# Layer norms ended in three passes, with a root on ScalarE, four weight rests on GpSimd and a last store in three pieces

## The chip, the cores and the metric

The kernel runs on the 8 cores of one Trainium2 chip, one program on all of them. Four cores (0, 2, 4, 6) carry a quarter of the prompt each, core 5 carries the sample stream, and the other three run the same program on zeros. The metric is the time on the device in microseconds (us) of the slowest core. Engines are named as in the profile: PE is TensorE, PEld its weight loads, DVE VectorE, ACT ScalarE, POOL GpSimd, SP SyncE, which here only issues DMAs.

## What is computed

One step of a two-layer encoder. Layer 0 mixes tokens by a Mamba-2 state-space block, layer 1 by a chunked gated MLP; each is followed by a squared-ReLU MLP, and each of the four sub-layers ends in a layer norm. Cut to what the change touches:

```python
def layer_norm(x, g, b):
    mu = jnp.mean(xf, axis=-1, keepdims=True)
    var = jnp.mean(jnp.square(xf - mu), axis=-1, keepdims=True)
    return ((xf - mu) * lax.rsqrt(var + LN_EPS) * g + b)
...
        x = layer_norm(DN_ALPHA * x + mix, ln1_g[i], ln1_b[i])
        x = layer_norm(DN_ALPHA * x + sq_relu_ffn(x, ffn_w1[i], ffn_w2[i]), ln2_g[i], ln2_b[i])
```

Every product is float32. The kernel makes it of three products of a faster format: a number is split into a rounded part (hi) and its rest (lo), and hi x hi, lo x hi and hi x lo are summed. So each weight tile is first rounded by ACT and its rest is then taken by DVE.

## The kernel before, in words

**The weight stream.** All weights are cut into 240 units of 128 x 1024 float32 (512 KB), read from HBM once, in the order of use. SP issues one DMA per unit (line 287) into a ring of 16 slots (`wraw`); from unit 65 (`WIDER`) on, 7 more slots (`wider`) are used, where the input lay. For a unit, ACT waits for its landing and for a free one of five work slots and writes `wh` (line 884, up to four units ahead of PE); DVE writes `wl`, the rest (line 1088); PE multiplies. The DMA that reuses a slot of the ring waits for the rest of the unit that lay in it: unit 64 waits for the rest of unit 48, a unit from 72 on for that of the unit 23 before it.

**The stages.** Units 0 to 47 belong to 8 groups of the state-space block (6 units each; PE lines 480, 517, 533, with small products between). Then come 16 units of the output projection (48 to 63), norm 0, 64 units of MLP (64 to 127), norm 1, 48 units of the gated MLP (128 to 175), norm 2, 64 units of MLP (176 to 239), norm 3 and the store of `y`. PE's products on units 48 to 239 are line 551.

**Before a norm.** `last_units` holds back the last three units of a stage (`HELD`): first their columns 0 to 511 go into one PSUM bank, then their columns 512 to 1023 into the next, so that the norm's first half can start while PE does the second. `norm_rows` (line 743) then spreads gain and shift over the partitions with four products of one row, and repeats one of them as a filler (`WARM_NORM`, 10 before norms 0 and 2, 8 before norm 1, none before norm 3).

**A norm** (`layer_norm`, DVE). Residual of one half (line 1307), its statistics (1309), the same for the other half, aggregate (1311), variance plus epsilon (1313). POOL raises that to the power -1/2 (line 445) while DVE centres and scales the first half (1320); `finish` multiplies by `rstd` and adds the shift (1330). PE transposes the finished columns (762), ACT rounds them (1019), DVE takes the rest. In norm 3 each half is centred, finished and stored by one DMA (line 318).

**POOL** otherwise makes decay masks, carried states (line 403, 410) and one inverse root per group (417, 419). After group 7 it has the last of these, the last state, two stores, and four roots for the norms.

## Time and profile before

| | us |
|---|---|
| runs shown | 537.38 and 538.34, median 537.86 |
| the profiled execution | 537.15 |
| its span on the slowest cores (1 and 7) | 535.1 |
| its span on the other cores | 532.7 to 533.6 |
| PE, DVE, ACT, POOL busy on core 7 | 519.4, 469.4, 373.0, 101.5 |

The span runs from a core's first to its last instruction; 2.0 us of the profiled execution lie around it, and the profiled execution itself is 0.7 us under the median. Times of instructions are counted from the span's start, on core 7 if nothing else is said. A PE shown as busy is a PE with products under way, not one at its peak.

### The profile page before, as it was taken

To read this page: it belongs to the slowest core of one execution; us is meant where nothing else is said; L and a number is where in the kernel's file an instruction comes from. 1 tells how busy PE (TensorE), PEld (TensorE's weight loads), DVE (VectorE), ACT (ScalarE), POOL (GpSimd) and SP (SyncE) were. 2 spreads that over 40 slices of the span, in tenths; PEclk is the share of its full clock that TensorE was granted. 3 is DMA by queue.
4 is the path that set the end of the run, shared out by engine and by line. 5 is a ranking of instruction groups with operands and counts; after the bars stand their busy time and mean duration, and the time that the engine had idled before them with its cause. 6 is when DMAs were issued, how large, how long until landed. Compare 5 with 4: busy or idle time off the path is not lost.

```text
span 535.1 us, 7417 instructions; the slowest of 8 cores (532.7 to 535.1 us)
## 1 busy us (share of the span) xinstructions
PE 519.4 (97%) x2576; PEld 433.4 (81%) x2576; DVE 469.4 (88%) x666; ACT 373.0 (70%) x493; POOL 101.5 (19%) x144
## 2 busy tenths in 40 slices
PE   6999999999999999899999999999999999999994
PEld 5788889898989898877788888878778878888883
DVE  3698969797979797999999898989999989989886
ACT  4595656565667566766498888849767749988871
POOL 1084643434343434220010000000100000000000
PEclk9999999999999999999999999999999999999998
DMA  7699944444444444189999999999999999999991
GB/s 224 205 327 334 284 160 128 128 125 132 137 121 130 127 122 134 51 250 308 323 327 311 329 338 299 338 338 317 327 337 302 327 341 329 314 337 334 319 299 40
DMA packets 38468, 133.18 MB, mean 249 GB/s; under 512 B 5232, under 2 KB 5488, under 8 KB 38368
## 3 DMA queue, kind: packets, MB, share of 16 engines
q1 hardware_dynamic: 37552, 130.04, 76.2%
q0 software_dynamic: 880, 2.67, 2.5%
q8 instruction: 21, 0.34, 0.3%
q14 instruction: 15, 0.12, 0.1%
HBM read 130.55 MB, written 2.15 MB: 248 GB/s over the span
## 4 chain that ended last, share of the span: by engine, by line
PE 73%; DVE 13%; DMA 9%; ACT 1%; issue 1%; POOL 1%; SPq 0%; DVEq 0%; ACTq 0%; POOLq 0%
PE ps L551 32%; PE ps L480 22%; DVE wl L1088 8%; DMA wraw<-wstream 8%; PE ps L533 4%; PE ps L517 3%; PE ps L680 2%; DMA xr<-x 1%; PE ps L743 1%; DVE acc L1132 1%; PE ps L657 1%; PE ps L693 1%; POOL mv L395 1%; PE ps L773 1%; PE ps L831 1%
## 5 line engine op out<-in xcount | busy, mean ns | idle before, releaser
L1088 DVE TENSOR_TENSOR wl<-wraw,wh 128x1024 fp32r<-128x1024 f32 x183 | 218.9, 1230 | 9.5 <-ACT wh L884 7.1
L884 ACT ACTIVATE wh<-wraw 128x1024 fp32r<-128x1024 f32 x183 | 189.2, 1063 | 29.9 <-PE ps L551 22.6
L480 PE MATMUL ps<-xs,wh 128*128 128x512 f32 x384 | 94.1, 394 | 2.1 <-DVE xs L1099 2.1
L480 PEld LDWEIGHTS ps<-xs,wh 128*128 128x128 f32 x384 | 70.9, 188 | 17.9 <-issue 1.7
L1088 DVE TENSOR_TENSOR wl<-wider,wh 128x1024 fp32r<-128x1024 f32 x56 | 66.3, 1219 | 6.0 <-ACT wh L884 4.3
L884 ACT ACTIVATE wh<-wider 128x1024 fp32r<-128x1024 f32 x56 | 57.3, 1062 | 12.8 <-PE ps L551 11.2
L1132 DVE SCALAR_TENSOR_TENSOR acc<-raw,conv_w,acc 128x512 f32<-128x512 f32 (+1 forms) x96 | 62.9, 655 | 3.0 <-ACT acc L914 0.4
L551 PE MATMUL ps<-wl,kh 128*128 128x512 f32 x192 | 62.0, 393 | 2.3 <-DVE wl L1088 2.3
L551 PE MATMUL ps<-wh,kh 128*128 128x512 f32 x192 | 62.1, 393 | 0.0
L551 PE MATMUL ps<-wh,kl 128*128 128x512 f32 x192 | 61.3, 390 | 0.0
L551 PE MATMUL ps<-wh,nh 128*128 128x512 f32 x192 | 60.3, 397 | 0.6 <-ACT nh L1019 0.6
L551 PE MATMUL ps<-wl,nh 128*128 128x512 f32 x192 | 59.6, 392 | 0.0
L551 PE MATMUL ps<-wh,nl 128*128 128x512 f32 x192 | 59.0, 391 | 0.0
L480 PE MATMUL ps<-xs,wl 128*128 128x512 f32 x192 | 48.6, 389 | 0.0
L551 PEld LDWEIGHTS ps<-wl,kh 128*128 128x128 f32 x192 | 35.9, 188 | 12.3 <-DVE wl L1088 5.0
L445 POOL TENSOR_TENSOR rstd<-dev,minus_half 128x1 f32<-128x1 f32 x4 | 2.2, 554 | 223.4 <-DVE dev L1313 223.4
L551 PEld LDWEIGHTS ps<-wl,nh 128*128 128x128 f32 x192 | 35.8, 188 | 8.5 <-DVE wl L1088 1.0
L551 PEld LDWEIGHTS ps<-wh,kl 128*128 128x128 f32 x192 | 36.0, 188 | 7.6
L480 PEld LDWEIGHTS ps<-xs,wl 128*128 128x128 f32 x192 | 36.0, 188 | 7.5
L551 PEld LDWEIGHTS ps<-wh,nl 128*128 128x128 f32 x192 | 35.8, 188 | 7.5
L551 PEld LDWEIGHTS ps<-wh,kh 128*128 128x128 f32 x192 | 35.6, 188 | 6.8
L551 PEld LDWEIGHTS ps<-wh,nh 128*128 128x128 f32 x192 | 34.9, 188 | 7.5 <-issue 1.1
(170 smaller groups left out, 659.6 us busy)
## 6 DMA issues: line engine op xcount, KB each, us to landing
wraw<-wstream SPq DMA_DIRECT2D x184, 512.0 KB, 19.0
wider<-wstream SPq DMA_DIRECT2D x56, 512.0 KB, 18.8
xr<-x SPq DMA_DIRECT2D x8, 256.0 KB, 7.8
h<-ssm_in POOLq DMA_DIRECT2D x8, 128.0 KB, 5.3
out_ssm_out<-hf POOLq DMA_DIRECT2D x8, 128.0 KB, 4.1
xtok<-x_tok SPq DMA_DIRECT2D x1, 512.0 KB, 6.7
wst<-w_spatial SPq DMA_DIRECT2D x1, 512.0 KB, 13.3
out_v_rows<-v POOLq DMA_DIRECT2D x1, 512.0 KB, 7.7
```

What stands on the lines that cost most here:

```text
L395: last = pool.tensor_scalar(m.mv[:, part, e], m.upto[:, :], da[:, h:h + 1], None, ALU.mult)
L480: return mm(m.ps[:, b, :], w[:, s, k * P:(k + 1) * P], x[:, k, :], start=first, stop=last)
L517: last = mm(m.ps[:, b, 0:2 * CT].rearrange("p (a t) -> p a t", a=2), w[:, u % SLOTS, at], m.xs[:, :, k, T - CT:T], start=(k, n) == (0, 0), ...
L533: last = mm(m.ps[:, b, 0:GW], own(x, 4 * half + i), w[:, u % SLOTS, i * GW:(i + 1) * GW], start=(half, n, i) == (0, 0, 0), stop=(half, n, ...
L551: last = mm(m.ps[:, bank + h, :], x, w[:, s, bank_cols(h)], start=k == 0 and part == "hh" and not add, stop=k == kn - 1 and part == "hl")
L657: last = pe.transpose(m.ps[:, 2 + half, at:at + P], a[:, 1 + j, c * P:(c + 1) * P], m.ident[:, :])
L680: mm(m.ps[:, 6, 0:GW], m.btok[:, c], m.xw[:, c], start=c == 0, stop=c == NCH - 2)
L693: last = mm(m.ps[:, 7, e * HD:(e + 1) * HD], m.dec[:, e], m.xdt[:, e * HD:(e + 1) * HD], start=True, stop=True)
L743: return mm(m.ps[:, bank, :], m.sel[0:ROWS_K, r:r + 1].to_broadcast([ROWS_K, P]), m.rows[0:ROWS_K, :], start=True, stop=alone)
L884: f(m.wh[:, u % SLOTS], m.wraw[slot_of(u)], ACT.Copy).then_inc(S["w_hi"], 1)
L1088: tt(m.wl[:, u % SLOTS], m.wraw[slot_of(u)], m.wh[:, u % SLOTS], ALU.subtract).then_inc(S["w_lo"], 1)
L1132: stt(a, r[:, t0 + k:T + k], w[:, k:k + 1], a, ALU.mult, ALU.add).then_inc(S["conv_tap"], 1)
```

## The change

`last_units` runs three passes over the held units: columns 0 to 511, columns 512 to 767, and columns 768 to 1023 into a PSUM bank of their own (`apart_bank`), which DVE adds to the residual afterwards. Norm 3 holds four units instead of three. Statistics are taken in quarters. The root is taken by ACT (`Sqrt`, with epsilon as bias), whose table is loaded ahead of norm 0 and again ahead of norm 2, and DVE inverts it (`reciprocal`) after the first centring; POOL's power is gone from the norms. The first centring of norms 0 to 2 covers 256 columns instead of 512. Fillers fall from 10 to 7 (8 to 5 before norm 1). The rests of units 50, 65, 129 and 177 go from DVE to POOL (`POOL_RESTS`); SP and PE wait for them by a semaphore of their own. In norm 3, POOL does columns 768 to 1023 from copies of gain and shift that ACT makes, and `y` is stored in pieces of 512, 256 and 256 columns.

```diff
-WARM_START, WARM_NORM = 14, 10
-HELD = 3
+WARM_START, WARM_NORM = 14, 7
+def held(n):
+    return 4 if n == 3 else 3
...
+POOL_RESTS = (U_OUT + 2, U_FFN0 + 1, U_V + 1, U_FFN1 + 1)
 def rest_split(S, u):
-    return S["w_lo"], u + 1
+    if u in POOL_RESTS:
+        return S["w_lo_pool"], POOL_RESTS.index(u) + 1
+    return S["w_lo"], u + 1 - sum(v < u for v in POOL_RESTS)
...
+LAST_PIECES = ((0, 4), (4, 6), (6, 8))
+def apart_bank(n):
+    return 1 if n else 6
```

POOL's program; the first of its rests stands between the root of group 6 and the last state:

```diff
     invert_rms(GROUPS - 2)
+    def weight_lo(u):
+        pool.wait_ge(S["w_hi"], u + 1)
+        pool.tensor_tensor(m.wl[:, u % SLOTS], m.wraw[slot_of(u)], m.wh[:, u % SLOTS], ALU.subtract).then_inc(S["w_lo_pool"], 1)
+    pool.wait_ge(S["x_turned"], 2 * GROUPS - 1)
+    weight_lo(U_OUT + 2)
     final_state(GROUPS - 1)
...
-    invert_deviation(0)
+    weight_lo(U_FFN0 + 1)
...
-    invert_deviation(1)
+    weight_lo(U_V + 1)
...
-    invert_deviation(2)
-    invert_deviation(3)
+    weight_lo(U_FFN1 + 1)
+    at = slice(6 * P, 8 * P)
+    pool.wait_ge(S["ln_rstd"], 4)
+    pool.tensor_scalar(m.r[:, at], m.r[:, at], m.mv2[:, 0:1], m.rstd[:, :], ALU.subtract, ALU.mult
+                       ).then_inc(S["last_centred"], 1)
...
+    pool.tensor_tensor(m.r[:, at], m.r[:, at], m.hsq[:, 0, 0:GW], ALU.mult).then_inc(S["last_centred"], 1)
...
+    pool.tensor_tensor(m.xn[:, at], m.r[:, at], m.hsq[:, 1, 0:GW], ALU.add).then_inc(S["last_piece"], 1)
```

The held units, the root and the norm:

```diff
+        last.then_inc(S["half_done"], 1)
+        for k in held_units:
+            for part in "hh lh hl".split():
+                last = columns(k, part, slice(BANK, BANK + GW), m.ps[:, bank + 1, 0:GW], False)
+        last.then_inc(S["half_done"], 1)
...
+        for k in held_units:
+            for part in "hh lh hl".split():
+                last = columns(k, part, slice(BANK + GW, UNIT), m.ps[:, apart_bank(n), 0:GW], True)
+            unit_done(last)
...
+    def deviation(n):
+        act.wait_ge(S["stats_aggr"], n + 1)
+        f(m.dev[:, :], m.mv2[:, 1:2], ACT.Sqrt, bias=m.eps[:, :]).then_inc(S["ln_shifted"], 1)
...
+    act.wait_ge(S["norm_shift"], 4)
+    for i, bank in enumerate((3, 7)):
+        f(m.hsq[:, i, 0:GW], m.ps[:, bank, GW:2 * GW], ACT.Copy).then_inc(S["rows_copied"], 1)
+    deviation(3)
...
+        residual(0)
+        statistics(0)
+        statistics(1)
+        residual(1)
+        statistics(2)
+        dve.wait_ge(S["unit_done"], last + 1)
+        at = slice(D - GW, D)
+        tt(m.r[:, at], m.r[:, at], m.ps[:, apart_bank(n), 0:GW], ALU.add).then_inc(S["res_ready"], 1)
+        dve.wait_ge(S["res_ready"], 3 * n + 3)
+        statistics(3)
...
+        def invert():
+            dve.wait_ge(S["ln_shifted"], n + 1)
+            dve.reciprocal(m.rstd[:, :], m.dev[:, :]).then_inc(S["ln_rstd"], 1)
```

**Where POOL's first rest stands.** POOL after the last carried state, before; the second row is the root of group 6, the third the last state:

```order
90 L403 TENSOR_TENSOR hst<-h_106,decays 128x256 [waits hf_decayed,y_done,h0_in1]
91 L417 TENSOR_SCALAR rms<-msum 128x1 [waits squared,hst_decayed]
92 L419 TENSOR_TENSOR inv_rms<-rms,minus_half 128x1 [waits rms_shifted]
93 L410 TENSOR_TENSOR hf<-hst,decays 128x256 [waits hf_out1,hst_ready]
94 L417 TENSOR_SCALAR rms<-msum 128x1 [waits squared]
```

The same place of POOL now, where `wl<-wraw,wh` is the rest of unit 50:

```order
91 L425 TENSOR_TENSOR hst<-h_106,decays 128x256 [waits hf_decayed,y_done,h0_in1]
92 L439 TENSOR_SCALAR rms<-msum 128x1 [waits squared,hst_decayed]
93 L441 TENSOR_TENSOR inv_rms<-rms,singles 128x1 [waits rms_shifted]
94 L462 TENSOR_TENSOR wl<-wraw,wh 128x1024 [waits w_hi,x_turned]
95 L432 TENSOR_TENSOR hf<-hst,decays 128x256 [waits hf_out1,hst_ready]
```

One instruction of 128 x 1024 has come in between the root of group 6 and the last state; its waits are for the rounded unit 50 and for PE's first transposes of group 7.

DVE at the same place of the program, before: the last convolution (`acc`), the rests of units 48 and 49, the evacuation of group 7, and then the rest of unit 50:

```order
261 L1132 SCALAR_TENSOR_TENSOR acc<-raw,conv_w,acc 128x128 x3
262 L1088 TENSOR_TENSOR wl<-wraw,wh 128x1024 x2
263 L1147 TENSOR_TENSOR xw<-ps,decays 128x512 x2
264 L1150 TENSOR_TENSOR xdt<-ps,dtok 128x256
265 L1151 TENSOR_TENSOR xsd<-ps,drow 128x256
266 L1088 TENSOR_TENSOR wl<-wraw,wh 128x1024
267 L1190 TENSOR_SCALAR y<-y,inv_rms 128x256
```

And now:

```order
261 L1205 SCALAR_TENSOR_TENSOR acc<-raw,conv_w,acc 128x128 x3
262 L1161 TENSOR_TENSOR wl<-wraw,wh 128x1024 x2
263 L1220 TENSOR_TENSOR xw<-ps,decays 128x512 x2
264 L1223 TENSOR_TENSOR xdt<-ps,dtok 128x256
265 L1224 TENSOR_TENSOR xsd<-ps,drow 128x256
266 L1263 TENSOR_SCALAR y<-y,inv_rms 128x256
```

The rest of unit 50 has left DVE's queue; the rests of 48 and 49 stand where they stood.

## Rows read from the trace of the kernel before

**Rows 1.** The page: the chain that ended last, by line.
```profile
PE ps L551 32%; PE ps L480 22%; DVE wl L1088 8%; DMA wraw<-wstream 8%; PE ps L533 4%; PE ps L517 3%; PE ps L680 2%; DMA xr<-x 1%; PE ps L743 1%; DVE acc L1132 1%; PE ps L657 1%; PE ps L693 1%; POOL mv L395 1%; PE ps L773 1%; PE ps L831 1%
```

**Rows 2.** Windows: stretch, each engine busy (x), PEclk, DMA share, GB/s.
```profile
210.00:226.50 16.50, 15.07 (x97) 13.39 (x95) 15.59 (x36) 11.23 (x21) 3.09 (x6) 1.00 0.12 41
227.00:522.90 295.90, 293.12 (x1334) 239.04 (x1333) 274.55 (x301) 227.52 (x272) 9.69 (x11) 1.00 0.99 319
525.00:531.00 6.00, 3.47 (x14) 2.56 (x14) 4.53 (x9) 0.00 (x0) 0.55 (x1) 1.00 0.00 0
```

**Rows 3.** Timeline of ACT: units 238 and 239 on core 7, unit 239 on core 3.
```profile
521.65 1.06 ACT L884 ACTIVATE wh<-wraw 128x1024 fp32r<-128x1024 f32 x1 [0.19 <-DMA wraw<-wstream]
522.89 1.06 ACT L884 ACTIVATE wh<-wraw 128x1024 fp32r<-128x1024 f32 x1 [0.19 <-DMA wraw<-wstream]
...
518.67 1.06 ACT L884 ACTIVATE wh<-wraw 128x1024 fp32r<-128x1024 f32 x1 [0.30 <-PE ps L551]
```

**Rows 4.** Waits of SP from 200 to 232 us, and SP's issue of unit 64.
```profile
SPq L287 <- DVE wl L1088: 27.9, 5, 12.0
...
226.51 0.33 SPq L287 DMA_DIRECT2D wraw<-wstream  x1
```

**Rows 5.** Timeline at the end of the groups: POOL, then DVE.
```profile
224.38 0.62 POOL L419 TENSOR_TENSOR inv_rms<-rms,minus_half 128x1 f32<-128x1 f32 x1
...
224.22 1.13 DVE L1132 SCALAR_TENSOR_TENSOR acc<-raw,conv_w,acc 128x128 f32<-128x128 f32 x3
225.27 2.35 DVE L1088 TENSOR_TENSOR wl<-wraw,wh 128x1024 fp32r<-128x1024 f32 x2
```

**Rows 6.** Timeline in group 7: POOL and DVE, both on SBUF.
```profile
195.67 1.21 DVE L1088 TENSOR_TENSOR wl<-wraw,wh 128x1024 fp32r<-128x1024 f32 x1
196.07 1.97 POOL L374 TENSOR_TENSOR rows<-rows_x,rows 32x512 fp32r<-32x512 f32 x1
...
196.81 1.25 DVE L1120 TENSOR_TENSOR raw<-raw,halo 128x3 f32<-128x3 f32 x1
```

**Rows 7.** Timeline of PE ahead of norm 0, then norm 1.
```profile
257.69 0.59 PE L762 MATMUL ps<-ident,xn 128*128 128x128 f32 x2 [0.68 <-DVE xn L1330]
...
350.16 3.41 PE L743 MATMUL ps<-rows,sel 96*128 96x512 f32 x14
353.40 0.57 PE L762 MATMUL ps<-ident,xn 128*128 128x128 f32 x2
```

**Rows 8.** Chain in order of time: products of 256 columns, then the end.
```profile
193.48 2.87 PE ps L533 x24
...
525.27 2.56 PE ps L551 x10
...
527.85 0.70 DVE r L1307
...
530.47 0.75 DVE xn L1330
...
531.91 0.75 DVE xn L1330
```

**Rows 9.** Groups by line and form: xcount | busy us, mean ns | idle before.
```profile
L410 POOL TENSOR_TENSOR hf<-hst,decays 128x256 f32<-128x256 f32 x8 | 6.1, 763 | 39.5 <-DVE hst L1163 39.5
L1309 DVE BATCH_NORM_STATS2 st<-r 128x6 f32<-128x512 f32 x8 | 5.6, 695 | 0.3
L1330 DVE SCALAR_TENSOR_TENSOR xn<-r,rstd,ps 128x256 f32<-128x256 f32 x9 | 4.3, 475 | 0.1
L1344 DVE TENSOR_TENSOR nl<-ps,nh 128x256 fp32r<-128x256 f32 x3 | 1.2, 416 | 0.0
L1391 DVE BATCH_NORM_AGGREGATE vmean<-st 128x2 f32<-128x24 f32 x1 | 0.3, 264 | 0.0
L1019 ACT ACTIVATE nh<-ps 128x256 fp32r<-128x256 f32 x9 | 3.5, 386 | 11.2 <-PE ps L762 11.2
L940 ACT ACT_TABLE_LOAD x7 | 9.0, 1283 | 0.1
```

More of the change, by code:

```diff
@@ L140, in __init__ @@
         self.after_r = put("after_r", [P, P], F32R)
-        self.minus_half = put("minus_half", [P, 1])
+        singles = put("singles", [P, 3])
+        self.minus_half, self.eps, self.spare = (singles[:, i:i + 1] for i in range(3))
         self.conv_w = put("conv_w", [P, TILES, TAPS + 1])
@@ L315, in sync_program @@
             sp.dma_start(m.wst[:, :, :], A["w_spatial"]).then_inc(S["ws_in"], 16)
-    for h in range(2):
-        sp.wait_ge(S["xn_ready"], 3 * len(CHUNKS) + h + 1)
-        sp.dma_start(A["y"][:, bank_cols(h)], m.xn[:, bank_cols(h)]).then_inc(S["y_out"], 16)
-    sp.wait_ge(S["y_out"], 2 * 16)
+    for n, (a, b) in enumerate(LAST_PIECES):
+        at = slice(a * P, b * P)
+        if n < len(LAST_PIECES) - 1:
+            sp.wait_ge(S["xn_ready"], 3 * len(CHUNKS) + n + 1)
+        else:
+            sp.wait_ge(S["last_piece"], 1)
+        sp.dma_start(A["y"][:, at], m.xn[:, at]).then_inc(S["y_out"], 16)
+    sp.wait_ge(S["y_out"], len(LAST_PIECES) * 16)
     for b in range(2):
@@ L580, in normed_units, with last_units, columns @@
             unit_done(part(k, "hh lh hl"))
-    def last_units(u0, kn, tile, bank):
-        for h in range(2):
-            for k in range(kn - HELD, kn):
-                i = tile(k)
-                last = tokens_unit(u0 + k, k, kn, m.kh[:, i], m.kl[:, i], bank, (h,))
-                if h == 1:
-                    unit_done(last)
-                elif k == kn - 1:
-                    last.then_inc(S["half_done"], 1)
+    def last_units(n, u0, kn, tile, bank):
+        def columns(k, part, at, out, first):
+            i, s, u = tile(k), (u0 + k) % SLOTS, u0 + k
+            if part == "hh":
+                pe.wait_ge(S["w_hi"], u + 1)
+            elif part == "hl":
+                pe.wait_ge(*rest_split(S, u))
+            x = m.kl[:, i] if part == "lh" else m.kh[:, i]
+            w = m.wl if part == "hl" else m.wh
+            return mm(out, x, w[:, s, at], start=first and k == kn - held(n) and part == "hh",
+                      stop=k == kn - 1 and part == "hl")
+        held_units = range(kn - held(n), kn)
+        for k in held_units:
+            i = tile(k)
+            last = tokens_unit(u0 + k, k, kn, m.kh[:, i], m.kl[:, i], bank, (0,))
+        last.then_inc(S["half_done"], 1)
[3 more added lines that the diff above has]
+        last.then_inc(S["half_done"], 1)
+        if n == 0:
+            pe.wait_ge(S["hf_ready"], GROUPS)
+        for k in held_units:
+            for part in "hh lh hl".split():
+                last = columns(k, part, slice(BANK + GW, UNIT), m.ps[:, apart_bank(n), 0:GW], True)
+            unit_done(last)
     def keep_warm(bank, n):
@@ L736, in tensor_program @@
     turn_y(GROUPS - 1)
-    out_units(range(7, 16 - HELD))
+    out_units(range(7, 16 - held(0)))
     pe.wait_ge(S["yt_lo"], 16)
-    last_units(U_OUT, 16, lambda k: k, 0)
+    last_units(0, U_OUT, 16, lambda k: k, 0)
     def row(bank, r, alone=True):
@@ L754, in norm_rows @@
         for _ in range(warm):
-            row(0 if n else 6, first)
+            row(0 if n else 7, first)
     def turn_normed(n, c):
@@ L793, in ffn @@
                     i = 8 * (c % 2) + k
[L794 removed]
+                    if c < 3 or k < KT - held(2 * layer + 1):
                         unit_done(tokens_unit(u0 + 8 * b + k, 8 * c + k, 32, m.kh[:, i], m.kl[:, i], 4,
@@ L1013, in scalar_program, with load_root @@
     round_y(GROUPS - 1)
+    def load_root():
+        f(m.spare[:, :], m.eps[:, :], ACT.Sqrt)
+    def deviation(n):
+        act.wait_ge(S["stats_aggr"], n + 1)
+        f(m.dev[:, :], m.mv2[:, 1:2], ACT.Sqrt, bias=m.eps[:, :]).then_inc(S["ln_shifted"], 1)
     def round_normed(n, last):
+        weights.upto(last + LEAD - 1)
+        deviation(n)
         weights.upto(last + LEAD)
@@ L1300, in layer_norm, with residual @@
             x = m.xn
-        for h in range(2):
+        def residual(h):
             at = bank_cols(h)
-            if h == 0:
-                dve.wait_ge(S["half_done"], n + 1)
-            else:
-                dve.wait_ge(S["unit_done"], last + 1)
+            dve.wait_ge(S["half_done"], 2 * n + h + 1)
             stt(m.r[:, at], x[:, at], ALPHA, m.ps[:, bank + h, :], ALU.mult, ALU.add).then_inc(S["res_ready"], 1)
-            dve.wait_ge(S["res_ready"], 2 * n + h + 1)
-            dve.bn_stats(m.st[:, h], m.r[:, at]).then_inc(S["stats"], 1)
@@ L1331, in finish @@
+        def invert():
+            dve.wait_ge(S["ln_shifted"], n + 1)
+            dve.reciprocal(m.rstd[:, :], m.dev[:, :]).then_inc(S["ln_rstd"], 1)
+            dve.wait_ge(S["ln_rstd"], n + 1)
+            dve.wait_ge(S["norm_shift"], n + 1)
+        def finish(a, b, centred):
+            at = slice(a * P, b * P)
+            dve.wait_ge(S["ln_scaled"], 3 * n + centred)
+            stt(m.xn[:, at], m.r[:, at], m.rstd[:, :], within(shift, a, b), ALU.mult, ALU.add
                 ).then_inc(S["xn_ready"], 1)
```

79 lines of the change are left out of this document (43 added, 36 removed).

## Prediction

> **What bounds the kernel now.** I read the page first, then the windows, the waits, and the timelines at three places. By the page PE and its products hold most of the chain that ended last, but DVE's weight rests and the stream of weights stand in it with 8% each [rows 1]; a share over the whole span doesn't say which of them sets the end. The windows do. From 227 to 522.9 us the 16 DMA engines are at a share of 0.99 and move 319 GB/s; from 210 to 226.5 us they are at 0.12 [rows 2]. So the stream has one start, and from there it runs full until the last unit has landed. The timeline of ACT shows what that means at the end: units 238 and 239 are rounded 0.02 us after they land, with ACT idle before them for want of a landing [rows 3]. On core 3, whose stream drains sooner, the same unit 239 is rounded at 518.67 us, and there ACT waits for PE [rows 3]; that core's span is 532.7 us against 535.1 us on cores 1 and 7. So the slowest cores end by the stream, 2.4 us behind where PE alone would end, and the metric takes them. A gain on PE between 227 and 523 us is worth nothing there; it only makes PE wait longer for landings.
>
> What starts the stream? SP waited 27.9 us between 200 and 232 us for weight rests of DVE, once for 12.0 us, and issued unit 64 at 226.51 us [rows 4]. By the code that DMA waits for the rest of unit 48. DVE takes this rest directly after its last convolution, from 225.27 us, with that of unit 49 behind it; two take 2.35 us, start to start 1.13, so the first ends at 226.5 us [rows 5]. Behind unit 64 in SP's queue stand units 65 to 71, whose slots are free already. The time therefore is: the end of the rest of unit 48, plus some 296 us of stream, plus the tail behind the last landing.
>
> **The change, part by part.** *Rest of unit 50 on POOL.* POOL ends the root of group 6 at 225.00 us [rows 5]. Neither of its two new waits holds it: PE makes the first transposes of group 7 ahead of its first product on unit 48, and ACT, which rounds up to four units ahead, has rounded unit 50. So its 128 x 1024 subtraction asks for SBUF at about 225.1 us, while DVE is in the last of three short convolution taps, and before DVE asks for the rest of unit 48. What happens then is shown in group 7: POOL's subtraction of 512 elements, asked for at 196.07 us, waits until DVE's rest ends at 196.88 us; then DVE's next instruction, an addition on three columns, takes 1.25 us, until POOL's ends at 198.04 us [rows 6]. This stands in five groups alike. Two SBUF-to-SBUF operations of DVE and POOL don't overlap, and the one that asked first goes first. From these rows POOL holds DVE off for 1.1 us per 512 elements, so 2.2 us for 1024. Bounds: by the lone 256-element operation (0.76 us in the mean [rows 9], which has waits for DVE in it) four times as much, 3.0 us; from below, nothing, if DVE's rest slips in ahead. I take 2.2 us plus 0.1 us for what is left of the tap: the rest of unit 48 ends at 228.8 instead of 226.5 us, and the stream starts 2.3 us later. I choose the row that shows both engines on just this kind of operation.
>
> The Trainium skill, SBUF — State Buffer, "Who interferes with whom", says that a VectorE instruction with two SBUF inputs and a GpSimd instruction that reads SBUF exclude each other, and that whichever issues first keeps the shared ports for the whole instruction. By that rule, with which rows 6 agree, taking work to GpSimd costs VectorE its full length; by the opposite reading, that they share bandwidth, the sum would lose its first term.
>
> What the move gives back: DVE is free of 1.21 us (one rest [rows 6]) behind the evacuation of group 7. The stream has started by then, and PE isn't waiting for that rest; it is worth nothing to the end. The other three rests (units 65, 129, 177) run on POOL when the next thing on DVE reads PSUM (line 1307), which POOL operations haven't slowed in the trace; each takes 1.2 us off DVE ahead of a norm. A slot's reuse is then up to a few us later or earlier, with some ten units of the stream queued ahead of it: nothing.
>
> *Norms 0 to 2.* Ahead of norm 1 PE does 14 rows in 3.41 us and finds the first columns ready 0.0 us later [rows 7]. Eleven rows are 0.7 us shorter. DVE has to be there by then. Before, it took 2.62 us from the second residual to the first finish (527.85 to 530.47 us [rows 8]); now add 0.42, statistics of a quarter 0.42 (an estimate, 0.695 for 512 columns shrunk as other DVE instructions do), aggregate 0.26, centring 256 columns 0.48, inverse 0.15 (an estimate, under the aggregate's 0.26), with handovers 1.85 us [rows 9], 0.8 us less. The root on ACT (an estimate of 0.2 us, from 0.39 us for 256 columns [rows 9]) hides under the centring. So PE gains 0.7 us at norms 1 and 2, and about 1.5 us at norm 0, where it stood 0.68 us and DVE was late by a rest as well [rows 7]. Some 2.9 us together, less the 2.3 us by which DVE's rest of unit 48 holds PE up too. PE comes to the last units about 0.6 us earlier, the stream 2.3 us later: PE waits. The two table loads on ACT (1.28 us each [rows 9]) stand where ACT runs rests ahead of PE, and are hidden by that lead; with it gone they would cost 1.3 us on PE, still less than PE now waits.
>
> *The tail.* Before, from the last rest's end: ten products of 512 columns in 2.56 us, then the first finish at 530.47 and the second from 531.91 us [rows 8]. Now one product of 512 columns and 24 of 256 are left, since four units are held: 0.33 + 2.87 us (24 such products took 2.87 us in a group [rows 8]), and 0.2 us until DVE sees the last: 528.66 us against 527.85. Then add, statistics and aggregate 1.16 us: 529.82. Centring 512 columns to 530.6. ACT copies two pieces (0.39 us each [rows 9]) once PE's four rows are through at 529.5, and only then takes the root: 530.5, inverse to 530.7, first finish from 530.75, 0.3 us later than before. Piece two ends at 532.4 us. POOL's piece: three operations on 256 columns of up to 0.76 us [rows 9], 2.2 us in all, end at 532.9 us against 532.66 for DVE's second finish before: +0.25. The last store is 128 instead of 256 KB; the old one was under way from 532.7 to 535.1 us, and half its bytes at the stream's 319 GB/s [rows 2] are -0.4 us. Together 0, between -0.5 and +0.8.
>
> **The sum.** Profiled execution 537.15 + 2.3 + 0 = 539.4 us; that execution stood 0.7 us under the median of the runs shown, so 537.86 + 2.3 = 540.1 us.
>
> **The rivals.** *A: the stream starts as before.* POOL is late by 0.3 us (225.1 against 225.27 is a narrow lead, and a tap of DVE is under way), or gets the ports only after the rests of 48 and 49. Then the first term is 0: 537.9 us, between 537.3 and 538.5. For it speaks that narrow lead; against it, that the lead is the same chain on every core (the root of group 6 follows the gate of the same group, one tap sequence ahead of the rest), and that in rows 6 the waiting POOL beat DVE's next instruction each time.
>
> *B: faster, by PE's path.* If the stream were no bound on the slowest core (a rate like core 3's, whose last unit was waited for by nobody), the end would be PE's: 532.7 on its span, less 0.6, with the tail unchanged, so about 3 us under now: 535.0 us. It decides where the last unit lands by about 520 us on every core. Against it: with a start 2.3 us later even a median core lands at about 522 us.
>
> *C: the clock falls in the tail.* With four units held, PE has 0.68 us of work per unit while landings come 1.25 us apart [rows 3], for four units. Before it did so for two or three, and from 525 to 531 us the granted clock was still 1.00, its upper level of 2.4 GHz [rows 2]. Should it fall to the lower one ahead of the 24 products, these take 5.7 instead of 2.9 us: 540.1 + 2.9 = 543.0 us.
>
> **How the numbers follow.** The forecast, a start later by 1.6 to 3.0 us with a tail of -0.5 to +0.8: 0.60, times of 539.0 to 541.5. Rival A 0.24, rival B 0.08, rival C 0.05, anything else 0.03. The range leaves out B and C and takes in A's middle: 537.0 to 541.7 us. 2% of this kernel's time is 10.7 us, about what a measurement can tell from no change by that bound; no case reaches it. Faster by over 2%: 0.01, within 2%: 0.97, slower by over 2%: 0.02.
>
> **What would show it.** In the changed kernel's trace: POOL's line 462 starts at about 225.1 us and lasts 2.2 to 2.5 us; DVE's rest of unit 48 ends at about 228.8 us; SP issues unit 64 just behind it; the DMA share is low until then and 0.99 after; ACT waits for landings over more of the last units than before; the rounding of unit 239 on core 7 starts at about 525.2 us; 12.2 us lie between its landing and the end. Fillers and rows ahead of norms 1 and 2 take 2.7 us with PE waiting under 0.2 us. I am wrong if unit 64 is issued at 226.5 us, or if the last unit lands no later than before although it is.

## The result, and the profile after

The changed kernel takes 539.62 us (median of 9 runs, 538.97 to 540.97) where the kernel before, measured beside it, takes 537.40 us (8 runs, 537.25 to 538.34). The ratio is 1.0040, with a 95% interval from 1.0029 to 1.0051: some 2.2 us slower. In some executions, whatever the kernel, the cores of one die run at a lower granted clock and the time is longer; all medians and ratios here are over the others. The profiled execution of the changed kernel took 538.97 us, 1.82 us over the one of before; its slowest core is again core 7, with a span of 537.0 us.

First the place at which the forecast looked, core 7 behind the last convolution. The timeline of the changed kernel, POOL, DVE, PE and SP (start, length, both in us, then engine, line and operation):

```profile
224.98 0.62 POOL L441 TENSOR_TENSOR inv_rms<-rms,singles 128x1 f32<-128x1 f32 x1
225.57 2.33 POOL L462 TENSOR_TENSOR wl<-wraw,wh 128x1024 fp32r<-128x1024 f32 x1
...
224.82 3.23 DVE L1205 SCALAR_TENSOR_TENSOR acc<-raw,conv_w,acc 128x128 f32<-128x128 f32 x3
227.98 2.35 DVE L1161 TENSOR_TENSOR wl<-wraw,wh 128x1024 fp32r<-128x1024 f32 x2
...
229.25 0.50 PE L584 MATMUL ps<-wl,kh 128*128 128x512 f32 x1 [3.60 <-DVE wl L1161]
229.59 0.40 PE L584 MATMUL ps<-wh,kh 128*128 128x512 f32 x1
...
229.22 0.33 SPq L304 DMA_DIRECT2D wraw<-wstream  x1
```

POOL's rest of unit 50 starts while DVE is in the last of its three taps. The three take 3.23 us instead of 1.13 [rows 5], and DVE's rest of unit 48 starts at 227.98 instead of 225.27 us. SP issues unit 64 at 229.22 instead of 226.51 us [rows 4]: 2.71 us later, where 2.3 were forecast. Of the 2.71 us POOL's rest accounts for 2.10, by which the taps are longer; the taps themselves began 0.60 us later than before (224.82 against 224.22 us). PE's row says what the forecast priced at nothing: PE stood for 3.60 us and waited for that very rest. Before, it stood for 1.47 us at the same place:

```profile
226.54 0.50 PE L551 MATMUL ps<-wl,kh 128*128 128x512 f32 x1 [1.47 <-DVE wl L1088]
```

Then the stream and the end of core 7: windows (stretch, each engine busy with its instructions, PEclk, DMA share, GB/s), and ACT's last two roundings:

```profile
210.00:229.00 19.00, 15.65 (x100) 13.88 (x98) 17.49 (x35) 11.62 (x21) 5.91 (x8) 1.00 0.12 36
229.30:524.00 294.70, 291.88 (x1350) 238.38 (x1350) 272.10 (x309) 231.22 (x278) 17.12 (x11) 1.00 0.99 320
525.00:531.00 6.00, 5.26 (x32) 4.21 (x32) 4.94 (x10) 0.36 (x2) 0.00 (x0) 1.00 0.00 0
```

```profile
522.79 1.06 ACT L937 ACTIVATE wh<-wraw 128x1024 fp32r<-128x1024 f32 x1 [0.18 <-DMA wraw<-wstream]
524.05 1.06 ACT L937 ACTIVATE wh<-wraw 128x1024 fp32r<-128x1024 f32 x1 [0.20 <-DMA wraw<-wstream]
```

Core 7 ends by its stream, as before: unit 239 is rounded at 524.05 us as it lands. But that is only 1.16 us later than the 522.89 us of [rows 3], since the stream ran 294.8 us from its start to this rounding, not 296.4. From there to the end of the span lie 12.9 instead of 12.2 us. 1.16 + 0.7 = 1.9 us is the difference of the two spans (537.0 and 535.1 us).

The tail shows where the 0.7 us are. DVE, ACT and POOL on core 7:

```profile
530.74 0.26 DVE L1396 BATCH_NORM_AGGREGATE mv<-st 128x2 f32<-128x24 f32 x1
...
531.70 0.16 DVE L1415 RECIPROCAL rstd<-dev 128x1 f32<-128x1 f32 x1
...
530.75 0.66 ACT L1149 ACTIVATE hsq<-ps 128x256 f32<-128x256 f32 x2 [5.64 <-PE ps L795]
531.30 0.30 ACT L1075 ACTIVATE dev<-mv,singles 128x1 f32<-128x1 f32 x1
...
531.98 1.22 POOL L486 TENSOR_SCALAR r<-r,mv,rstd 128x256 f32<-128x256 f32 x1 [100.03 <-DVE rstd L1415]
533.28 0.72 POOL L490 TENSOR_TENSOR r<-r,hsq 128x256 f32<-128x256 f32 x1
534.09 0.72 POOL L492 TENSOR_TENSOR xn<-r,hsq 128x256 f32<-128x256 f32 x1
```

POOL's three operations take 2.83 us from first start to last end, not 2.2, and end at 534.81 us. The one with two scalars is the dear one, at 1.22 us.

The other cores tell another story, and it begins in the column PEclk, the granted clock of TensorE. The windows of all cores of the changed kernel from 226 to 234.5 us, here cores 0, 2 and 7:

```profile
core 0: us, PE busy (x) PEld busy (x) DVE busy (x) ACT busy (x) POOL busy (x), PEclk, DMA share, GB/s
226.00:234.50 8.50, 6.70 (x25) 5.49 (x26) 6.55 (x12) 6.24 (x10) 0.52 (x2) 0.80 0.70 225
...
core 2: us, PE busy (x) PEld busy (x) DVE busy (x) ACT busy (x) POOL busy (x), PEclk, DMA share, GB/s
226.00:234.50 8.50, 5.70 (x15) 4.61 (x16) 6.50 (x10) 5.80 (x8) 1.46 (x1) 0.60 0.37 111
...
core 7: us, PE busy (x) PEld busy (x) DVE busy (x) ACT busy (x) POOL busy (x), PEclk, DMA share, GB/s
226.00:234.50 8.50, 4.77 (x23) 3.74 (x23) 7.44 (x10) 5.79 (x8) 1.90 (x1) 1.00 0.33 97
```

A mean of 0.80 over 8.5 us is 3.4 us at half the clock, and 0.60 is 6.8 us. Cores 0, 1, 3 and 4 stand at 0.80, cores 2, 5 and 6 at 0.60, core 7 at 1.00. In the kernel before all eight stand at 1.00 in this window; core 2's:

```profile
226.00:234.50 8.50, 7.87 (x40) 6.51 (x41) 8.39 (x15) 6.43 (x9) 1.53 (x1) 1.00 0.75 203
```

So on seven cores of the changed kernel the granted clock fell to 0.50, the lower level of 1.2 GHz, behind PE's wait of 3.6 us or still in it. Shorter windows of the changed kernel place it, here core 0 and then core 2:

```profile
228.30:231.60 3.30, 3.30 (x10) 2.52 (x9) 2.70 (x6) 3.20 (x4) 0.00 (x0) 0.50 0.87 266
...
227.28:231.60 4.32, 2.80 (x7) 2.22 (x8) 4.32 (x7) 3.92 (x7) 0.18 (x1) 0.50 0.09 13
```

On core 2 the clock had fallen 1.5 us before PE's wait was over at 228.80 us, so that 5.3 of the 6.8 us fall on products. The timelines of PE on core 2 and core 7 show it in the products themselves:

```profile
228.80 0.80 PE L584 MATMUL ps<-wl,kh 128*128 128x512 f32 x1 [3.61 <-DVE wl L1161]
...
231.53 1.05 PE L584 MATMUL ps<-wh,kl 128*128 128x512 f32 x2
...
260.82 0.58 PE L814 MATMUL ps<-ident,xn 128*128 128x128 f32 x2 [0.46 <-DVE xn L1423]
```

```profile
230.75 0.63 PE L584 MATMUL ps<-wh,kl 128*128 128x512 f32 x2
...
259.60 0.59 PE L814 MATMUL ps<-ident,xn 128*128 128x128 f32 x2 [0.45 <-DVE xn L1423]
```

Two products of 512 columns take 1.05 us on core 2; on core 7, at the full clock, the same pair takes 0.63 us. From the waiting product to norm 0 core 2 needs 32.02 us (260.82 - 228.80) and core 7 30.35 us (259.60 - 229.25): 1.7 us for the lower clock. PE comes to norm 0 on core 2 at 260.82 us, where it came at 257.27 us before: 3.55 us late, and its span is 2.8 us longer (536.2 against 533.4 us). Core 3, with the short stretch, comes to norm 0 1.8 us late and its span is 1.0 us longer. From norm 0 to the end of the span cores 2, 3, 5 and 6 need 275.3 to 275.6 us, cores 1, 4 and 7 276.6 to 277.4 us: on these three the stream adds 1 to 2 us. In the kernel before, the same count is 276.1 us on cores 2, 3, 4 and 6, and 277.7 and 277.4 us on cores 1 and 7. So in the first measurement two limits lay close together: core 7 ended at 537.0 us by its stream, core 2 at 536.2 us by PE.

### The profile page after: what moved, and what is told of

It reads as the page before. It is cut to its first block, busy times and chain, and to the rows that moved or that the text cites. A ratio compares the mean times of both kernels' runs of the same rounds, so it can differ in the third digit from the quotient of the medians.

```text
span 537.0 us, 7509 instructions; the slowest of 8 cores (533.7 to 537.0 us)
## 1 busy us (share of the span) xinstructions
PE 518.7 (97%) x2606; PEld 433.4 (81%) x2606; DVE 468.7 (87%) x677; ACT 377.4 (70%) x503; POOL 112.7 (21%) x148
## 4 chain that ended last, share of the span: by engine, by line
PE 58%; issue 20%; DVE 12%; DMA 4%; SPq 2%; POOL 2%; ACT 1%; POOLq 0%; DVEq 0%; ACTq 0%
PE ps L584 23%; PE ps L513 19%; DVE wl L1161 7%; DMA wraw<-wstream 4%; PE ps L566 3%; PE ps L550 2%; PE ps L732 2%; DVE acc L1205 1%; PE ps L709 1%; PE ps L745 1%; POOL mv L417 1%; SPq L307 1%; PE ps L884 1%; SPq L304 1%; PE ps L825 1%
## 5 line engine op out<-in xcount | busy, mean ns | idle before, releaser
L1161 DVE TENSOR_TENSOR wl<-wraw,wh 128x1024 fp32r<-128x1024 f32 x180 | 214.7, 1230 | 11.3 <-ACT wh L937 10.0
L1161 DVE TENSOR_TENSOR wl<-wider,wh 128x1024 fp32r<-128x1024 f32 x55 | 65.1, 1220 | 5.4 <-ACT wh L937 3.7
L1205 DVE SCALAR_TENSOR_TENSOR acc<-raw,conv_w,acc 128x512 f32<-128x512 f32 (+1 forms) x96 | 65.1, 678 | 2.9 <-ACT acc L967 0.4
L584 PE MATMUL ps<-wl,kh 128*128 128x512 f32 x179 | 57.4, 395 | 4.8 <-DVE wl L1161 4.8
L584 PE MATMUL ps<-wh,kh 128*128 128x512 f32 x179 | 57.2, 394 | 0.0
L584 PE MATMUL ps<-wh,kl 128*128 128x512 f32 x179 | 56.5, 390 | 0.0
L584 PEld LDWEIGHTS ps<-wl,kh 128*128 128x128 f32 x179 | 33.4, 188 | 14.9 <-DVE wl L1161 8.3
L584 PEld LDWEIGHTS ps<-wh,kl 128*128 128x128 f32 x179 | 33.6, 188 | 7.1
L584 PEld LDWEIGHTS ps<-wh,kh 128*128 128x128 f32 x179 | 33.2, 188 | 6.3
L417 POOL TENSOR_SCALAR mv<-upto,da_h 128x128 fp32r<-128x128 f32 x32 | 27.5, 874 | 50.0 <-PE ps L720 36.7
## 6 DMA issues: line engine op xcount, KB each, us to landing
wst<-w_spatial SPq DMA_DIRECT2D x1, 512.0 KB, 12.2
```

The source lines that it names most:

```text
L417: last = pool.tensor_scalar(m.mv[:, part, e], m.upto[:, :], da[:, h:h + 1], None, ALU.mult)
L584: last = mm(m.ps[:, bank + h, :], x, w[:, s, bank_cols(h)], start=k == 0 and part == "hh" and not add, stop=k == kn - 1 and part == "hl")
L1161: tt(m.wl[:, u % SLOTS], m.wraw[slot_of(u)], m.wh[:, u % SLOTS], ALU.subtract).then_inc(S["w_lo"], 1)
L1205: stt(a, r[:, t0 + k:T + k], w[:, k:k + 1], a, ALU.mult, ALU.add).then_inc(S["conv_tap"], 1)
```

## The experiments

All were run in three sittings of four kernels, each beside the kernel before, whose median there was 535.96, 536.17 and 535.88 us: 1.2 to 1.5 us under the first measurement. A second run of the changed kernel is among them. Ratios are to the kernel before of the same sitting, with a 95% interval.

| run | edit | us | ratio (interval) |
|---|---|---|---|
| c0_after_here | the changed kernel | 537.64 | 1.0033 (1.0020 to 1.0046) |
| e1_rest50_dve | changed, rest of unit 50 on DVE | 533.73 | 0.9960 (0.9948 to 0.9972) |
| e2_rest50_alone | before, rest of unit 50 on POOL | 540.27 | 1.0074 (1.0061 to 1.0087) |
| e3_no_pool_rests | changed, no rest on POOL | 537.75 | 1.0031 (1.0019 to 1.0043) |
| e4_hold_stream | before, unit 64 held | 536.12 | 1.0006 (0.9997 to 1.0015) |
| e6_after_early_stream | changed, unit 64 earlier | 537.96 | 1.0035 (1.0021 to 1.0048) |
| e7_rest50_fillers | e2, with 20 fillers at the wait | 538.48 | 1.0038 (1.0022 to 1.0054) |
| e11_after_fillers | changed, with the same fillers | 536.62 | 1.0010 (1.0001 to 1.0019) |
| e8_rest50_late | changed, POOL's rest of 50 behind DVE's of 49 | 534.15 | 0.9964 (0.9952 to 0.9977) |
| e9_no_pool_ten_fillers | e3 with 10 fillers | 536.54 | 1.0008 (0.9998 to 1.0018) |
| e13_three_rests_alone | before, rests of 65, 129, 177 on POOL | 535.43 | 0.9993 (0.9984 to 1.0002) |
| e10_combined | e1, unit 64 earlier, root sooner | 533.64 | 0.9952 (0.9935 to 0.9968) |

**PE's path in two pieces.** The traces allow a finer count than the medians, whose intervals are 0.5 us and more to either side. The first piece runs from SP's issue of unit 64, which follows the rest of unit 48 at once, to PE's first transposes of norm 0; the second from there to the end of the core's span. Where the stream adds nothing, the first agrees within 0.1 us on all cores of a kernel at the same clock, and the second within 0.4 us. "Short" and "long" are cores with 3.4 and 6.8 us at the granted clock of 0.50 at unit 48.

| profiled execution | rest of 48 to norm 0, us | norm 0 to the end, us |
|---|---|---|
| before | 31.2 | 276.1 (four cores) |
| e2 | short 32.0, long 32.9 to 33.2 | 276.1 to 276.2 |
| e7 | 31.2 | 276.1 to 276.3 |
| e13 | 30.3 | 276.0 to 276.3 |
| e3 | 31.5 | 276.0 to 276.1 (three cores at the full clock) |
| e9 | 31.5 | 276.2 to 276.5 (seven cores at the full clock) |
| c0 | short 31.1 to 31.3, long 32.0 to 32.4 | 275.4 to 275.7 |
| e11 | 30.4 | 275.3 to 275.5 |
| e1 | 30.4 | 275.3 to 275.6 |
| e10 | not counted (unit 64 is early) | 275.1 to 275.3 |

**Which part costs: e1 and e2.**

```diff
-POOL_RESTS = (U_OUT + 2, U_FFN0 + 1, U_V + 1, U_FFN1 + 1)
+POOL_RESTS = (U_FFN0 + 1, U_V + 1, U_FFN1 + 1)
```

> The changed kernel with the rest of unit 50 back on DVE; the other three rests stay on POOL. Theory (the stream's start): DVE's third tap takes 0.35 instead of 2.46 us, SP issues unit 64 some 2.2 us earlier than the changed kernel does, the last unit lands 1.2 to 2.4 us earlier, and the time is 1.2 to 2.2 us under the changed kernel: 537.4 to 538.4 us, ratio to the kernel before 1.000 to 1.002. Rival (the tail and the norms cost it): unit 64 is issued earlier but the time stays within 0.5 us of 539.6, ratio 1.004.

And the kernel before with this part alone:

```diff
+POOL_RESTS = (U_OUT + 2,)
...
     invert_rms(GROUPS - 2)
+    pool.wait_ge(S["x_turned"], 2 * GROUPS - 1)
+    weight_lo(U_OUT + 2)
     final_state(GROUPS - 1)
```

> The kernel before with the rest of unit 50 moved to POOL at the changed kernel's place, and nothing else. Theory: unit 64 is issued 2.2 us later, the last unit lands about as much later, and the time is 1.2 to 2.4 us above the kernel before, ratio 1.002 to 1.0045. Rival (tail and norms): within 0.4 us of the kernel before, ratio 0.999 to 1.001.

One subtraction taken to POOL ahead of DVE's is worth 4.3 us in the kernel before, and 3.9 us in the changed one (537.64 - 533.73). Without it the change is a gain of 2.2 us (1.5 to 2.8 by the interval). Both runs lie outside what their theory of a late stream gave, e1 by 0.4% and e2 by 0.3%. The cost is more than the 2.3 us by which unit 64 was to start late, and in e2 the windows show the clock again, on all eight cores; here cores 0 and 2:

```profile
226.00:234.50 8.50, 7.15 (x27) 5.90 (x28) 6.54 (x12) 6.52 (x10) 0.51 (x2) 0.80 0.74 233
...
226.00:234.50 8.50, 6.60 (x19) 5.39 (x20) 6.09 (x10) 5.89 (x8) 0.56 (x1) 0.60 0.56 137
```

**Is it the stream's start: e4 and e6.** In e4 SP holds unit 64 until the rest of unit 50 is done, and POOL does no rest:

```diff
+        elif u == U_OUT + RAWS:
+            sp.wait_ge(*rest_split(S, U_OUT + 2))
```

> The kernel before, with SP's issue of unit 64 waiting for the rest of unit 50 instead of that of unit 48, so that no instruction of any engine but SP moves; the rest of unit 50 ends 4.1 us later than that of unit 48. Theory (the stream sets the end on the slowest cores): the last unit lands 3.5 to 4.2 us later and the time rises by 3 to 4.2 us, ratio 1.0055 to 1.008. Rival (the engines' own delay set the end): the first landing behind unit 64 is still ahead of its use, so the time stays within 0.5 us.

SP issued unit 64 at 231.68 us on core 7, and its last unit was rounded at 521.19 us as it landed:

```profile
231.68 0.33 SPq L289 DMA_DIRECT2D wraw<-wstream  x1
...
521.19 1.06 ACT L886 ACTIVATE wh<-wraw 128x1024 fp32r<-128x1024 f32 x1 [0.17 <-DMA wraw<-wstream]
```

The stream started some 4 us later than the rest of unit 48 allowed, more than POOL's rest costs it, and the median rose by 0.2 us. The theory, which asked for 3 to 4.2 us, is out. The stream drained sooner here than in the first profile, so it had slack, and just that much: on cores 0, 3, 4 and 7 the last unit was again waited for. (The profiled execution, 537.99 us, was itself above the median, but not by the hold: its slowest core, 4, began the rest of unit 48 at 227.12 us, 2.2 to 3.4 us behind six of the other cores, and needed 276.4 us behind norm 0.) In e6 the changed kernel gets unit 64 early instead, into the first of the seven slots that need no wait for a rest:

```diff
-WIDER = U_OUT + RAWS + 1
+WIDER = U_OUT + RAWS
```

> The changed kernel with unit 64 already in the seven slots where the input lay, so that SP issues it some 6 us earlier (3.8 us before the old kernel's 226.5 us, and not behind POOL's rest at all). Theory of the prediction ('the stream sets the end, and POOL's rest delays its start'): the time falls by 2.3 us or more, to the kernel before's or under it. Theory 'clock': the stream's start is not what costs; the clock still falls at 227 us, and the time is the changed kernel's within 0.8 us.

SP and ACT on core 1, the slowest:

```profile
224.31 0.91 SPq L304 DMA_DIRECT2D wider<-wstream  x2
...
522.26 1.06 ACT L937 ACTIVATE wh<-wraw 128x1024 fp32r<-128x1024 f32 x1 [0.30 <-PE ps L584]
```

Unit 64 is issued at 224.31 us, ahead of POOL's rest, and ACT waits for PE at the end, not for a landing. All eight cores show the lower clock at unit 48 again. The time is that of c0_after_here, 0.3 us more. By both runs the start of the stream was not what cost in these sittings.

> The changed kernel itself, beside the three below on one chip. By the run e1_rest50_dve (0.996 of before) and what the rest of unit 50 on POOL cost the kernel before (0.74%) it should stand at 1.0034 of before, as the 1.0040 measured first. Theory 'clock': a stretch at 0.50 at 227 to 230 us on most cores. Rival 'stream': the last landing is what the end waits for on the slowest core.

It repeats the first ratio within its interval, and all eight cores show the lower clock. ACT's last rounding on its slowest core, core 2, waits for PE:

```profile
521.97 1.06 ACT L937 ACTIVATE wh<-wraw 128x1024 fp32r<-128x1024 f32 x1 [0.29 <-PE ps L584]
```

**Is it the wait or the clock: e7 and e11.** Both keep POOL's rest and give PE products to do while it waits; their results are thrown away. The first wait in the edit is for their PSUM bank to be free.

```diff
             elif part == "hl":
+                if u == U_OUT and halves == (0,):
+                    pe.wait_ge(S["hf_ready"], GROUPS - 1)
+                    keep_warm(6, 20)
                 pe.wait_ge(*rest_split(S, u))
```

> The kernel before with the rest of unit 50 on POOL (as the run e2_rest50_alone, 540.3 us, 4.3 us over the kernel before), and 20 products of 128 columns into a free bank, thrown away, that PE does between the first two products on unit 48 and its wait for the rest of that unit. Theory 'clock': of those 4.3 us about 2.3 are DVE's later rest, for which PE waits, and the rest is the granted clock of 0.50 (1.2 GHz) for 3.4 or 6.8 us behind that wait. With PE kept busy no core shows 0.50 at 226 to 232 us, and the time is 2.0 to 2.6 us over the kernel before instead of 4.3. Rival 'stream': the time follows from unit 64 being issued later; it still is, and the time stays at 4.3 over. Rival 'wait alone': the whole 4.3 us are lost in waiting for rests or evacuations on DVE behind POOL; the clock returns and the time stays.

> The changed kernel with 20 products of 128 columns into a free bank between PE's first two products on unit 48 and its wait for the rest of that unit, as in e7_rest50_fillers. Theory 'clock': no core shows 0.50 at 226 to 232 us, and the time is 1.2 to 2.2 us under the changed kernel; what is left over e1_rest50_dve is the wait of 2.3 us. Rival: the time is the changed kernel's within 0.5 us.

The windows of e7 from 226 to 234.5 us stand at 1.00 on all cores. Core 2's, then PE's fillers on core 2 with the product behind them, and SP's issue of unit 64 there:

```profile
226.00:234.50 8.50, 8.50 (x60) 7.56 (x58) 7.39 (x10) 5.79 (x8) 1.86 (x1) 1.00 0.36 110
```

```profile
225.41 4.62 PE L613 MATMUL ps<-upto,ones 128*128 128x128 f32 x40
229.79 0.48 PE L568 MATMUL ps<-wl,kh 128*128 128x512 f32 x1
...
229.17 0.33 SPq L293 DMA_DIRECT2D wraw<-wstream  x1
```

Twenty products of 128 columns, 0.23 us each in two records, were a few too many. On core 2 SP saw the rest at 229.17 us, while PE began its product on it only at 229.79 us: about 0.6 us too late, and e11 is alike. That cost nothing: from the rest of unit 48 to norm 0 e7 needs the 31.2 us of the kernel before, and e11 the 30.4 us of e1, since PE has further waits for DVE on the way (on core 7 the kernel before stands 0.52 us for `xsd`, 3 us behind the rest). By the same table and the profile of the first measurement the lower clock cost 0.8 us on a short core and 1.7 to 2.1 us on a long one. In the times e7 is 2.0 us quicker relative to before than e2 (2.3 over it instead of 4.3), and e11 1.0 us quicker than c0_after_here; its theory had asked for 1.2 to 2.2, and the two intervals alone (0.4 to 2.1 us) would not quite exclude its rival. What is left is the wait alone: by the traces the 2.1 us by which the taps are longer, in the times 2.9 us of e11 over e1. The rival that the clock comes back and the time stays is out by e7, and in e11 by the traces.

The Trainium skill, TensorE: Matmul & The Clock Gate, "Part 1: The HAM clock gate", says that a monitor sets TensorE's clock by how busy the array has been, and halves it behind an idle stretch. The traces agree: 0.50 at a wait of 3.6 us on 31 of 32 cores (the changed kernel twice, e2 and e6), 1.00 behind one of 1.5 us (e8) and behind a wait filled with products (e7, e11).

**The order on POOL and DVE: e8.**

```diff
-    pool.wait_ge(S["x_turned"], 2 * GROUPS - 1)
+    pool.wait_ge(*rest_split(S, U_OUT + 1))
     weight_lo(U_OUT + 2)
```

> The changed kernel with POOL's rest of unit 50 made to wait until DVE has done the rest of unit 49, so that it runs beside DVE's evacuation of group 7, which reads PSUM, and not ahead of the rest of unit 48. Theory 'order': what costs is that POOL takes SBUF ahead of the rest of unit 48, not that POOL does the rest of unit 50. The rest of unit 48 ends at 226 to 227 us, no core shows a clock of 0.50 at 227 us, and the time is that of the run e1_rest50_dve (0.996 of before) within 0.3%. Rival 'any rest on POOL here costs': POOL's root and last state of group 7 come 2.3 us later and hold up the output projection; the time is 1 to 2.5 us over e1_rest50_dve.

POOL still does the rest of unit 50. POOL, DVE and PE on core 2:

```profile
227.10 2.39 POOL L462 TENSOR_TENSOR wl<-wraw,wh 128x1024 fp32r<-128x1024 f32 x1 [2.70 <-DVE wl L1161]
...
224.67 2.35 DVE L1161 TENSOR_TENSOR wl<-wraw,wh 128x1024 fp32r<-128x1024 f32 x2
226.94 1.28 DVE L1220 TENSOR_TENSOR xw<-ps,decays 128x512 f32<-128x512 f32 x2
...
225.94 0.50 PE L584 MATMUL ps<-wl,kh 128*128 128x512 f32 x1 [1.51 <-DVE wl L1161]
```

It now lies beside DVE's reads of PSUM, of which two take 1.28 us, as in the kernel before. PE waits 1.51 us, no core leaves the full clock, and the time is e1's. What costs is the order, not the engine; moving the rest there brings nothing either.

**What the norms are worth, and with what: e3, e9, e13.** e3 has no POOL rest at all; e9 has ten fillers again in addition (`WARM_NORM` 7 to 10); e13 is the kernel before with only the rests of units 65, 129 and 177 on POOL.

> The changed kernel with no weight rest on POOL; the norms, the root, the fillers, the held units and the three-piece store stay. Theory: the stream starts as before the change, PE's gains at three norms are lost in waiting for landings, and only the tail shows, 0.7 us longer than before on the slowest core: 537.4 to 538.6 us, ratio 1.000 to 1.002. Rival (PE's path counts): the norms' gain of 0.7 us each reaches the end and the time is 1 us or more under the kernel before, ratio under 0.999.

> The run e3_no_pool_rests (all rests on DVE, 537.8 us, 1.8 us over the kernel before, with a clock of 0.50 for 3.4 to 6.8 us at norm 0 on five cores) with ten fillers ahead of norms 0 and 2 and eight ahead of norm 1 again. Theory 'clock at the norm': with seven fillers PE stands idle at norm 0 until DVE has ended the first columns and the clock falls; ten cover that wait. No stretch at 0.50 at 256 to 259 us, and the time is 0 to 0.8 us under the kernel before. Rival 'DVE is simply late at the norms': fillers change nothing, since PE waits for the same instruction of DVE; the time stays at 1.5 to 2.1 us over the kernel before.

> The kernel before with only the rests of units 65, 129 and 177 on POOL, ahead of the roots of norms 0 to 2; norms, fillers and tail are as before. Theory 'the rests carry the gain': e1_rest50_dve, at 0.996, owes its 2.2 us to these three rests, since e9_no_pool_ten_fillers, which has the new norms and tail without them, stands at 1.0008; so 0.995 to 0.998. Rival 'the norms carry it': the new norms with fewer fillers need the rests only as cover against the clock; alone they give under 0.5 us: 0.999 to 1.001.

PE's first transposes of norm 0 on core 0, in e3, e9, e1 and e13, and for e3 and e9 the window of core 0 from 255.5 to 264.5 us:

```profile
256.80 0.73 PE L804 MATMUL ps<-ident,xn 128*128 128x128 f32 x2 [1.59 <-DVE xn L1413]
...
255.50:264.50 9.00, 7.50 (x22) 5.72 (x23) 7.16 (x15) 2.54 (x6) 0.00 (x0) 0.62 0.96 327
```

```profile
257.24 0.59 PE L804 MATMUL ps<-ident,xn 128*128 128x128 f32 x2 [0.90 <-DVE xn L1413]
...
255.50:264.50 9.00, 7.90 (x37) 5.96 (x36) 8.27 (x18) 4.36 (x9) 0.00 (x0) 1.00 1.01 335
```

```profile
255.75 0.59 PE L812 MATMUL ps<-ident,xn 128*128 128x128 f32 x2 [0.44 <-DVE xn L1421]
```

```profile
255.66 0.58 PE L777 MATMUL ps<-ident,xn 128*128 128x128 f32 x2
```

With seven fillers and the rest of unit 65 on DVE, PE stands for 1.59 us and the clock falls here too, on five cores (0.62 over 9 us is 6.8 us at half clock on core 0; four others have 3.4 us). With ten it stands for 0.90 us, and only core 4 falls. With POOL doing that rest it stands for 0.44 us, and no core falls. So three fewer fillers cost 1.2 us without the POOL rests (e3 against e9 in ratio), and the new norms give nothing while DVE is late by a rest (e9). e3 came out slower than both of its theories had it, and e9 slower than its theory, with one core at the lower clock where none was expected. The rests alone give 0.4 us or nothing in the times (e13), where their theory had 1 to 2.7 us: PE's fourteen rows still end no sooner. Together they give 2.2 us (e1).

The table of PE's path says where. Up to norm 0 the rests alone are enough: 30.3 us in e13, as in e1, against 31.2. Behind norm 0 it takes the pair: 275.4 us in e1 against 276.1 in e13. e13's time is the one its rival gave, but its rival took the rests only for cover against the lower clock, and they are more: cores 2, 4 and 6 of e3 kept the full clock, and still needed 31.5 and 276.1 us.

**Together: e10.**

```diff
-WIDER = U_OUT + RAWS + 1
+WIDER = U_OUT + RAWS
...
+    deviation(3)
     act.wait_ge(S["norm_shift"], 4)
...
-    deviation(3)
...
-        centre(0, 4 if n == 3 else 2)
+        centre(0, 2)
         invert()
         if n == 3:
+            centre(2, 4)
```

> The changed kernel with the rest of unit 50 on DVE (as e1_rest50_dve), unit 64 already in the seven slots where the input lay, so that the stream starts some 3.8 us earlier, and in the last norm ACT's root ahead of its two copies and the first centring 256 columns wide. Theory: where PE is the bound, the stream gives nothing and the tail 0.2 to 0.5 us: 0 to 0.1% under e1_rest50_dve; on a core that the stream bounds it gives what that core lacks. Rival 'stream': if the stream's start counted, the time would fall by 2 to 3.8 us under e1_rest50_dve.

At 0.9952 it is the quickest of all, but its interval holds e1's and e8's ratios: over e1 it shows 0.1% or nothing. The earlier stream gave no 2 us, against the rival. The tail did move, as expected: the end comes 275.1 to 275.3 us behind norm 0, in e1 275.3 to 275.6, and on core 0 POOL starts 0.97 us behind the start of the aggregate, not 1.24 as on core 7 of the changed kernel.

```profile
525.70 0.26 DVE L1394 BATCH_NORM_AGGREGATE mv<-st 128x2 f32<-128x24 f32 x1
...
526.67 1.23 POOL L484 TENSOR_SCALAR r<-r,mv,rstd 128x256 f32<-128x256 f32 x1 [97.74 <-DVE rstd L1413]
```

## Why the prediction came out where it did

The time, 539.62 us, lies 0.5 us under the forecast of 540.1 and in its range. The mechanism behind the number was right in its first half and wrong in its second, and that the number fits is luck. Even on core 7, for which it was worked out, three sizes cancel: the stream started 2.7 us later and not 2.3, ran 294.8 us and not some 296, so that unit 239 was rounded at 524.05 us and not at 525.2, and the tail took 0.7 us more and not 0.

**Right: the order on DVE and POOL.** POOL's rest was to hold DVE off by its full length, 2.2 us, and about did: it is 2.33 us long (2.2 to 2.5 was the mark to look for), and the taps are 2.10 us longer, on every core. The rows of group 7 [rows 6] were the right ones to scale, though such an addition of 1.25 us stands in three groups on core 7 (at 116.92, 143.72 and 196.81 us), not in five. The taps of 3.23 instead of 1.13 us agree with the exclusive ports of the Trainium skill, SBUF — State Buffer, "Who interferes with whom". Rival A, a start as before, did not happen on any core.

**The step that failed: "the time therefore is the end of the rest of unit 48, plus some 296 us of stream, plus the tail", and with it "a gain on PE between 227 and 523 us is worth nothing".** It holds for the core it was read from: on core 7 the last unit was waited for and PE with it, before and after. It isn't enough for the kernel. Where it was tried, holding the stream back by more than 2.3 us cost 0.2 us (e4), starting it sooner gave nothing (e6), and PE's gain at the norms was worth 2.2 us (e1). The prediction put the stream "2.4 us behind where PE alone would end", from the spans of cores 3 and 7; but core 3 had come to norm 0 1.1 us sooner (256.56 against 257.69 us), long before any landing of the stream was short. By the count behind norm 0 (277.4 against 276.1 us) the stream was only 1.3 us behind PE's path on core 7. The same hold-up of PE that the prediction subtracted as "the 2.3 us by which DVE's rest of unit 48 holds PE up too" was a cost of its own, 2.1 us.

**Missing: the clock at unit 48.** The granted clock was considered in the tail alone (rival C), where it stayed at 1.00 until PE's last products. It fell where PE's wait grew from 1.5 to 3.6 us. By the traces PE's path on a long core has 2.1 us of wait and 1.7 to 2.1 us of clock more, and 0.8 us at norm 0 and 0.8 us behind it less: 2.2 to 2.6 us later. The second measurement has 1.8 us (537.64 against 535.88, 1.1 to 2.5 by its interval), the first 2.2 us. The sum of the prediction was 2.3 + 0. The two agree by coincidence of sizes, not of terms; the first measurement, with 2.2 us, can't tell the two ways apart, and in its profile the slowest core was still one that the stream bounds.

**Terms that were mis-sized.** The norms: 0.7 us of PE at each of norms 1 and 2 and 1.5 us at norm 0 were forecast, 2.9 us in all. The traces have 0.8 us up to norm 0 and 0.4 us at each of the others. By PE's first transposes on core 7 norm 1 comes 95.31 us behind norm 0 (354.91 - 259.60) and before it came 95.71 us behind it (353.40 - 257.69): 0.4 us. PE's rows did fall from 3.41 to 2.72 us and PE waited for nothing there, as forecast:

```profile
352.19 2.72 PE L795 MATMUL ps<-rows,sel 96*128 96x512 f32 x11
354.91 0.59 PE L814 MATMUL ps<-ident,xn 128*128 128x128 f32 x2
```

The other 0.3 us must lie between the two norms; part of it is that 18 products of 256 columns start 0.12 us apart where 9 of 512 started 0.23 us apart, 2.16 against 2.07 us. The cause of the rest is open. At norm 0 PE still stands 0.45 us for DVE. The tail: forecast at 0, between -0.5 and +0.8; it was +0.7 us on core 7. On cores that wait for no landing it was 0: the aggregate of norm 3 comes 0.4 us sooner behind norm 2 (93.75 against 94.12 us on core 3), and the end 0.4 us later behind the aggregate. The term that was too small is POOL's piece, "three operations on 256 columns of up to 0.76 us". Two take 0.72 us, but the one with two scalar operands 1.22 us. A row of before comes near it: POOL's `TENSOR_SCALAR` of 128 x 128 with one scalar column (line 395) took 0.60 us in the median of 64, and twice that is 1.2 us for 256 columns. The Trainium skill, GPSIMD Engine Reference, "3.1 Elementwise — side-by-side cycle accounting", has GpSimd at about twice VectorE's time on two inputs, and the rests agree (2.33 against 1.21 us). The form with two scalars is dearer here than the one with two inputs.

**The rivals.** B, "faster, by PE's path", named the bound of the later measurements with the wrong sign. It gave PE a gain of 0.6 us by subtracting a wait of 2.3 us, and left the clock out. Its own condition, that the last unit lands by about 520 us, was met in c0_after_here (by the traffic of the DMA engines at 519.5 us at the latest), and the kernel was slower. C did not happen.

**Open.** Why core 7 alone kept the full clock in the first profile, with the same wait of 3.60 us as the others, and what decides between 3.4 and 6.8 us at half clock, no run here settles. In the first profiles seven of eight cores of the kernel before waited for the landing of unit 239, and six at least of the changed one; in c0_after_here none did. Why the stream drained later there is open. Holding the stream or starting it sooner was not tried under those conditions, and there the first term of the prediction may well stand.
